# Tiled x and y, and the first norm's vector in the weights, in a two-input encoder trunk

### What does this kernel compute?

```python
def mixer_ab(h, w_in, sgu_gain, w_s, b_s, w_out):
    p = h @ w_in
    u = gelu(p[..., :512]); v = gelu(p[..., 512:1024]); f = p[..., 1024:]
    v = rmsnorm(v per head of 128, sgu_gain)
    s = einsum('hpq,bnqhd->bnphd', w_s, v in chunks of 128) + b_s
    a = u * s
    ff = fftn(f in groups of 128, axes=(sequence, group), norm='ortho').real
    return concatenate([a, ff]) @ w_out
def mixer_c(h, w_in, conv_w, conv_b, w_out):
    gate_b, gate_c, z = split(h @ w_in, 3)
    return (gate_b * dwconv3(gate_c * z, conv_w, conv_b)) @ w_out
def conv_ffn(h, w_up, conv_w, conv_b, w_down):
    g, val = split(dwconv3(h @ w_up, conv_w, conv_b), 2)
    return (silu(g) * val) @ w_down
def trunk(x, ...):
    for l in range(2):
        x = x + (mixer_ab, mixer_c)[l](rmsnorm(x, norm_mix[l]), ...)
        x = x + conv_ffn(rmsnorm(x, norm_ffn[l]), ...)
    return rmsnorm(x, final_norm)
```

### Which lines change?

x and y are laid out tile by tile: in DRAM and in SBUF, a tile is one contiguous run per partition (8 chunks of 411 columns) in place of 8 runs. The prompt's x and y carry the 3 halo columns on each side. The long input's x is loaded in five tiles in place of six. The constants come in three transfers in place of twelve. The vector of norm 4 is multiplied into the weights as they are cast, in two halves, so the norm itself is one product; its chunks are split 5 to VectorE and 3 to GpSimd for the prompt, 2 and 6 for the long input (6 and 2, and 8 and 0, before). The long input's v and u weights are cast in the prompt's last down projection, ahead of the wfT weights. The order of SyncE's queue changes at the start and between the two inputs, as do the places of some casts. The edges of the long input are loaded into HR and not into a staging buffer.

```diff
+HIGH4 = {"p": 5, "s": 2}
+XNEED = [0, 1, 2, 3, 4, 4]
-    xt = {"p": din("xt_p", [128, 8, 2048]), "s": din("xt_s", [128, 8, W])}
+    xt = {s: din("xt_" + s, [128 * 8 * W]) for s in SLABS}
-    X = XR[:, :].rearrange("p (c n) -> p c n", c=8)
+    XT = [XR[:, 8 * t0:8 * (t0 + tn)].rearrange("p (c n) -> p c n", c=8) for t0, tn in TT]
-    EDG = WSTR[:, 2048:3048].rearrange("p (c n) -> p c n", c=8)
+    EDGR = HR[:, 16432:18432].bitcast(F32)
+    EDG = EDGR.rearrange("p (c n) -> p c n", c=8)
-    FRONT_UNITS = {"p": ("wv", "wu", "wf"), "s": ("wfT", "wv", "wu")}
+    FRONT_UNITS = {"p": ("wv", "wu", "wf"), "s": ("wv", "wu", "wfT")}
...
     def sp_program(e):
...
                 if wplan[kk][0][0:2] == ("oab", "s") and kk < wat["oab", "s", 0, 0] + NST:
-                    e.wait_ge(*S_zpm[15])
-                    e.wait_ge(*S_hd["s", 4, 5])
+                    if m < 2:
+                        e.wait_ge(*S_zpm[14 + m])
...
         def x_tile(s, t):
-            if s == "p":
-                t0, tn = TT[t]
-                lo, hi = max(t0, HALO), min(t0 + tn, HALO + 2048)
-                e.dma_start(out=X[:, :, lo:hi], in_=xt[s][:, :, lo - HALO:hi - HALO]).then_inc(S_xin[t].s, 16)
-            else:
-                lo, hi, i0 = uv_cols(s, t)
-                for k, (t0, tn) in enumerate(TT):
-                    if t0 < hi and t0 + tn > lo:
-                        e.wait_ge(*S_yst[k]["p"])
-                e.dma_start(out=X[:, :, lo:hi], in_=xt[s][:, :, lo:hi]).then_inc(S_xin[t].s, 16)
+            lo, n = 128 * 8 * TT[t][0], 8 * TT[t][1]
+            if s == "s":
+                e.wait_ge(*S_yst[t]["p"])
+            e.dma_start(out=XR[:, lo // 128:lo // 128 + n], in_=xt[s][lo:lo + 128 * n].rearrange("(p n) -> p n", p=128)
+                        ).then_inc(S_xin[t].s, 16)
...
-            e.dma_start(out=yout[s][:, :, lo - HALO:hi - HALO], in_=X[:, :, lo:hi]).then_inc(S_yst[t].s, 16)
+            e.dma_start(out=yout[s][lo:lo + 128 * n].rearrange("(p n) -> p n", p=128), in_=XR[:, lo // 128:lo // 128 + n]
+                        ).then_inc(S_yst[t].s, 16)
...
+        for dst, src in [(CON[:, :], con_d[:, :]), (CONB[:, :], conb_d[:, :]), (T1, wsT_d.rearrange("q h p -> q (h p)"))]:
+            e.dma_start(out=dst, in_=src).then_inc(S_const.s, 16)
+        weights_to(2)
         x_tile("p", 0)
-        consts = [...]
-        for dst, src in consts:
-            e.dma_start(out=dst, in_=src).then_inc(S_const.s, 16)
         x_tile("p", 1)
-        weights_to(2)
-        x_tile("p", 2)
-        weights_to(wat["wv", "p", 3] + 1)
-        x_tile("p", 3)
         weights_to(wat["wu", "p", 3])
-        x_tile("p", 4)
+        for t in (2, 3, 4):
+            x_tile("p", t)
+        weights_to(wat["wf", "p", 3])
...
+        edge_in(0)
+        weights_to(wat["wu", "s", 3])
+        store("p", 0)
+        store("p", 1)
+        x_tile("s", 0)
+        store("p", 2)
+        x_tile("s", 1)
         weights_to(wat["wfT", "s", 3])
-        for t in range(4):
-            store("p", t)
-        weights_to(wat["wu", "s", 3])
-        e.wait_ge(*S_wbf[wat["wu", "s", 3]])
-        edge_in(0)
-        x_tile("s", 0)
-        store("p", 4)
-        x_tile("s", 1)
+        store("p", 3)
+        x_tile("s", 2)
         e.wait_ge(*S_wpm[3, 3])
         e.wait_ge(S_zst.s, S_zst.end)
-        for j in range(NPAIR):
-            ...
+        for j in range(3):
+            z_pair(j)
+        store("p", 4)
+        x_tile("s", 3)
+        for j in range(3, NPAIR):
+            z_pair(j)
+            if j == 4:
+                x_tile("s", 4)
...
-            if j in (0, 2, 8, 18):
-                x_tile("s", {0: 2, 2: 3, 8: 4, 18: 5}[j])
...
     def act_program(e):
...
-                e.copy(out=dst, in_=WST[kk % NST][:, 0:n]).then_inc(S_wbf.s, 1)
+                if key[0] in ("wv", "wu", "wf"):
+                    g = 32 + 2 * key[2]
+                    e.activation(out=dst[:, 0:512], in_=WST[kk % NST][:, 0:512], func=AF.Copy, scale=gvec[:, g:g + 1])
+                    e.activation(out=dst[:, 512:1024], in_=WST[kk % NST][:, 512:1024], func=AF.Copy,
+                                 scale=gvec[:, g + 1:g + 2]).then_inc(S_wbf.s, 1)
+                else:
+                    e.copy(out=dst, in_=WST[kk % NST][:, 0:n]).then_inc(S_wbf.s, 1)
...
+                    if c[1] and s == "p" and t == 0:
+                        cast_to(wat["wv", "s", 0] + o)
...
-                if st == ("sq", 4, 2) and s == "p":
-                    cast_to(wat["wu", "p", 3])
+                if s == "p" and st in (("sq", 4, 0), ("sq", 4, 1), ("h", 4, 0, 0)):
+                    cast_to(wat["wv", "p", 0] + {"sq": 2 + 2 * st[2], "h": 7}[st[0]])
+                elif s == "p" and st[0] == "d4" and st[1] in (1, 2) and st[2] == 0:
+                    cast_to(wat["oab", "p", 0, 0] + (1 if st[1] == 1 else 5))
...
-                elif st == ("sq", 4, 0) and s == "s":
-                    e.wait_ge(*S_hd["p", 3, 4])
-                    e.wait_ge(*S_hp["p", 3, 4])
-                    cast_to(wat["wu", "s", 3])
...
     def dve_program(e):
...
             for src, lo, cn, at in norm_parts(s, n, t):
+                R = RS2[ns_no[s, n, t] % 2][:, at:at + cn]
+                if n == 4:
+                    ins = e.tensor_tensor(out=norm_out(s, n, t, c)[:, at:at + cn], in0=src[:, c, lo:lo + cn], in1=R, op=ALU.mult)
...
     def high(s, n):
-        return 8 if (s, n) == ("s", 4) else HC
+        return HIGH4[s] if n == 4 else HC
...
     def pool_program(e):
...
+            if n == 4:
+                e.wait_ge(*S_nrs[s, n, t])
...
+                for src, lo, cn, at in norm_parts(s, n, t):
+                    ins = e.tensor_tensor(out=norm_out(s, n, t, c)[:, at:at + cn], in0=src[:, c, lo:lo + cn],
+                                          in1=RS2[ns_no[s, n, t] % 2][:, at:at + cn], op=ALU.mult)
...
-        e.memset(BIG[:, 0:4, :], 0.0).then_inc(S_pool0.s, 1)
+        e.memset(BIG[:, 0:4, 0:HALO], 0.0).then_inc(S_pool0.s, 1)
+        e.memset(BIG[:, 0:4, W - HALO:W], 0.0).then_inc(S_pool0.s, 1)
...
     def pe_program(e):
...
             if i == 0:
                 h_ready(s, 4, UVN[s][T])
-                e.wait_ge(*S_wbf[wat["wu", s, 3]])
+                e.wait_ge(*S_wbf[wat["wv", s, 3]])
...
+            if (T, o) == (0, 0):
+                e.wait_ge(*S_wbf[wat["wu", s, 3]])
```

More of the change, by code:

```diff
@@ L35 @@
 UVN = {"p": [0, 1, 2, 3, 4, 4], "s": [0, 1, 2, 3, 4, 5]}
+XNEED = [0, 1, 2, 3, 4, 4]
 UVB = {"p": (0, 1, 5, 7), "s": (0, 1)}
 NPAIR = 64
+CONST = [("gvec", 40), ("gain", 4), ("bias", 512), ("ccw", 24), ("ccb", 8), ("fcw", 264), ("fcb", 88), ("mask_p", 48), ("mask_s", 48)]
+NCON = sum(n for _, n in CONST)
 UNITS = {}
@@ L86, in build_program @@
     xe = din("xe_s", [2, 128, 1000])
-    yout = {s: nc.dram_tensor("y_" + s, [128, 8, 2048], F32, kind="ExternalOutput").ap() for s in SLABS}
+    yout = {s: nc.dram_tensor("y_" + s, [128 * 8 * W], F32, kind="ExternalOutput").ap() for s in SLABS}
     Zd = nc.dram_tensor("Z_s", [128, 129, D], BF16).ap()
@@ L119, in build_program @@
     BIG = BR[:, :].rearrange("p (c n) -> p c n", c=8)
-    mask3 = {s: maskt[s][:, 0:48].rearrange("p (c m) -> p c m", c=8) for s in SLABS}
+    mask3 = {s: con["mask_" + s].rearrange("p (c m) -> p c m", c=8) for s in SLABS}
     def bank(b, n=512):
@@ L431, in build_program @@
     every_d = [(g, b) for g in range(4) for b in range(4)]
-    S_const = Sig(nc, "const_in", range(12), 16)
-    S_pool0 = Sig(nc, "pool_memsets", range(6))
+    S_const = Sig(nc, "const_in", range(3), 16)
+    S_pool0 = Sig(nc, "pool_memsets", range(5))
     S_wsT = Sig(nc, "wsT_cast", range(1))
-    S_xin = [Sig(nc, "x_in%d" % t, SLABS if t < 5 else ["s"], 16) for t in range(6)]
+    S_xin = [Sig(nc, "x_in%d" % t, SLABS, 16) for t in range(5)]
     S_edg = Sig(nc, "edges_in", range(2), 16)
@@ L497, in build_program @@
     S_hd = Sig(nc, "h_low_chunks", every_ns)
-    S_hp = Sig(nc, "h_high_chunks", [k for k in every_ns if k[:2] != ("s", 4)])
-    S_hg = Sig(nc, "h_high_gain", [k for k in every("h") if k[3] >= HC and k[:2] != ("s", 4)])
+    S_hp = Sig(nc, "h_high_chunks", every_ns)
+    S_hg = Sig(nc, "h_high_gain", [k for k in every("h") if k[3] >= HC and k[1] != 4])
     S_ug = Sig(nc, "up_g_done", every_up)
@@ L580, in norm_parts @@
         if (s, n) != ("s", 4):
-            return [(X, *TT[t], 0)]
+            return [(XT[t], 0, TT[t][1], 0)]
         lo, hi, i0 = uv_cols(s, t)
-        parts = [(X, lo, hi - lo, i0)]
+        parts = [(XT[k], max(lo, t0) - t0, min(hi, t0 + tn) - max(lo, t0), i0 + max(lo, t0) - lo)
+                 for k, (t0, tn) in enumerate(TT) if t0 < hi and t0 + tn > lo]
         if t == 0:
@@ L705, in cast_to @@
                 if key[0] in ("wv", "wu"):
+                    if key == ("wv", "s", 0):
+                        e.wait_ge(*S_gm["p", 1, NFC - 1, 4])
                     w = 0 if key[0] == "wv" else 1
@@ L809, in v_chunk @@
             e.wait_ge(*S_vm[s, T, i])
```

(31 more changed lines are left out.)

137 lines of the change are left out of this document (62 added, 75 removed).

### Where does the old version spend its time?

The page is one execution under the profiler, slowest core; times in us unless marked ns, Lnnn a source line. Parts: engine busy times, 40 slices in busy tenths (PEclk is TensorE's granted clock), DMA queues, the critical chain, the costliest instruction groups (busy, mean ns, idle before and its releaser), DMA issues.

```text
span 3249.2 us, 59292 instructions; the slowest of 8 cores (3216.8 to 3249.2 us)
## 1 busy us (share of the span) xinstructions
PE 2891.7 (89%) x17700; PEld 1608.6 (50%) x17700; DVE 2132.9 (66%) x3503; ACT 1881.3 (58%) x2697; POOL 1199.9 (37%) x1088
## 2 busy tenths in 40 slices
PE   2789999999989899999818879999999999999994
PEld 1345555554444455555406655555554555555552
DVE  2647768667544776766815437867778557877875
ACT  3446868766565686776624326745645436745742
POOL 2404566665453466666401104312213004312313
PEclk8899999999999999999959989999999999999997
DMA  8022364552455235445496552222221232222117
GB/s 212 27 68 95 129 188 142 172 171 96 136 177 181 89 125 184 145 162 184 81 211 193 167 168 95 81 77 79 71 87 53 69 101 87 72 88 81 67 58 104
DMA packets 140929, 387.51 MB, mean 119 GB/s; under 512 B 13776, under 2 KB 35536, under 8 KB 140496
## 3 DMA queue, kind: packets, MB, share of 16 engines
q1 hardware_dynamic: 103760, 283.03, 29.3%
q10 hardware_dynamic: 36864, 100.68, 9.4%
HBM read 333.33 MB, written 50.33 MB: 118 GB/s over the span
## 4 chain that ended last, share of the span: by engine, by line
PE 66%; DVE 10%; issue 7%; ACT 7%; DMA 6%; POOL 2%; ACTq 1%; SPq 1%; DVEq 0%; POOLq 0%
PE PS L1359 27%; PE PS L1326 24%; PE PS L1375 6%; DVE HR L1011 2%; DMA WSTR<-wpack 2%; PE PS L1544 2%; DVE SCR L1024 2%; DMA Z_s<-SCR 2%; ACT SCR L912 1%; PE PS L1337 1%; DVE SCR L1031 1%; ACT WBFR L714 1%; DMA WBFR<-Z_s 1%; PE PS L1498 1%; PE PS L1394 1%
## 5 line engine op out<-in xcount | busy, mean ns | idle before, releaser
L1359 PE MATMUL PS<-HR,WBFR 128*128 128x413 bf16 (+1 forms) x7040 | 1255.6, 340 | 22.2 <-DVE SCR L1027 19.7
L1359 PEld LDWEIGHTS PS<-HR,WBFR 128*128 128x128 bf16 x7040 | 687.6, 98 | 582.1 <-issue 38.0
L1326 PE MATMUL PS<-BR,WBFR 128*128 128x411 bf16 (+2 forms) x4800 | 866.5, 339 | 47.5 <-ACT WBFR L714 14.5
L1251 POOL TENSOR_TENSOR BR<-SCR 128x411 bf16<-128x411 f32 (+1 forms) x440 | 433.3, 989 | 917.2 <-ACT SCR L743 650.4
L990 DVE TENSOR_TENSOR XR<-PS,XR 128x411 f32<-128x411 f32 (+2 forms) x800 | 459.1, 583 | 364.6 <-PE PS L1326 361.0
L1326 PEld LDWEIGHTS PS<-BR,WBFR 128*128 128x128 bf16 x4800 | 464.2, 98 | 439.9 <-issue 78.2
L714 ACT CAST WBFR<-WSTR 128x1024 bf16<-128x1024 f32 (+1 forms) x408 | 389.6, 988 | 302.2 <-PE PS L1326 260.6
L1271 POOL TENSOR_SCALAR SCR<-SCR,stat 128x1024 bf16<-128x1024 f32 x128 | 365.8, 2858 | 21.9 <-POOL stat L1269 21.9
L1024 DVE SCALAR_TENSOR_TENSOR SCR<-PS,fcw_s,SCR 128x411 f32<-128x411 f32 (+1 forms) x440 | 281.3, 639 | 124.4 <-ACT SCR L781 124.1
L781 ACT ACTIVATE SCR<-PS,fcb_s,fcw_s 128x411 f32<-128x411 f32 (+1 forms) x440 | 303.3, 689 | 96.2 <-PE PS L1359 94.7
L1375 PE MATMUL PS<-HR,WBFR 128*128 128x413 bf16 (+3 forms) x1920 | 349.7, 343 | 9.5 <-DVE XR L990 4.6
(11 more groups left out here) (134 smaller groups left out, 1907.0 us busy)
## 6 DMA issues: line engine op xcount, KB each, us to landing
WSTR<-wpack SPq DMA_DIRECT2D x328, 512.0 KB, 4.4
SCR<-xa_s ACTq DMA_DIRECT2D x128, 512.0 KB, 4.3
WSTR<-wpack SPq DMA_DIRECT2D x96, 384.0 KB, 3.8
Z_s<-SCR ACTq DMA_DIRECT2D x128, 256.0 KB, 3.1
WBFR<-Z_s SPq DMA_DIRECT2D x64, 512.0 KB, 4.9
XR<-xt_s SPq DMA_DIRECT2D x4, 1536.0 KB, 18.3
XR<-xt_p SPq DMA_DIRECT2D x3, 1644.0 KB, 15.3
y_p<-XR SPq DMA_DIRECT2D x3, 1644.0 KB, 30.1
```

What stands on the lines that cost most here:

```text
L1251: e.tensor_tensor(out=BIG[:, i % 8, h0:h0 + nout], in0=SG[m % 2][:, 0:nout], in1=CV[m % 3][:, 0:nout], op=ALU.mult).then_inc(S_gm.s, 1)
L1326: ins = e.matmul(bank(b, tn), lhsT=wslot(wkey)[:, w], rhs=BIG[:, r, t0:t0 + tn], start=(j == 0), stop=(j == len(rows) - 1))
L1359: ins = e.matmul(bank(b, hn), lhsT=wslot(wkey)[:, c * 128:(c + 1) * 128], rhs=H[:, c, h0:h0 + hn], start=(c == 0), stop=(c == 7))
```

### How fast was the old version?

| | |
|---|---|
| three runs, us | 3251.68, 3249.41, 3493.63 (median 3251.68) |
| profiled execution, us | 3250.78, span of the slowest core 3249.2 |
| spans of the 8 cores, us | 3216.8 to 3249.2 |
| granted clock of the 8 cores | 0.96 to 0.969 of full |
| busy us | PE 2891.7, DVE 2132.9, ACT 1881.3, POOL 1199.9 |
| DMA | 387.51 MB, mean 119 GB/s |

### What was predicted before the run?

TensorE was taken to bound the kernel's body (2891.7 of 3249.2 us busy), so its idle stretches count; savings of 20, 10, 35, 8 and 7 us sum to 80, giving 3170 us, range 3138 to 3198.

### Did it help?

The kernel now needs 2.3% less time.

The changed kernel takes 3176.1 us (median) against 3250.6; the ratio is 0.9767, with a 95% interval of 0.9745 to 0.979. That is 76 us of 3250, with 3170 forecast and 3138 to 3198 as the range.

The account below looks back on a forecast made before the run.

Parts of the forecast that it names:

- The total: Whole kernel: all terms together save 80 us, a little over 2%, giving 3170 us.
- The start: Before the first v product: three weights load ahead of x, four casts instead of eight; product near 40, minus 20 us.
- The front of the prompt: Prompt's first products: TensorE's waits for GpSimd's chunks (16.0 us) and the output weight's cast (8.1 us) shrink; minus 10 us.
- Between the inputs: Prompt's end to long input's first v product: earlier casts and x requests put that product at 1668; minus 35 us.
- What was forecast to be given back there: Between the inputs: folded weights' loads queue behind a store and x tile; eight casts delay the square 5 to 10 us.
- The second front: Long input's first products: the 6.3 us wait for the output cast mostly goes, x loads collide less; minus 8 us.
- The tail: After the last norm: 13 KB runs replacing 1.6 KB may save 5 to 10 us of a 28.9 us store; 7 taken.
- The rival: Whole kernel: in-order waits delay prompt norms, x loads bind its front, GpSimd finishes last; about 3270 us (within 2%: 0.24).

### Why was the prediction right on the whole, and where its steps missed?

The main cause of the 76 us is that the stores of y no longer consist of short runs packed into rows of 8192 B, where in four tiles of five every run begins at an odd DRAM address ("odd" is: no multiple of 256 B). With y alone put back to these eight runs of 1.6 KB per partition the changed kernel took 3215.7 us, 44 us more by the ratios (0.9902 against 0.9767). The length of the runs is not what costs: with equally short runs, each at a multiple of 256 B and in rows of 8960 B, it took 3181.2 us (ratio 0.98), and its last store landed 6.6 us after the last norm, where the old form gave 31.5. Most of the rest is the start, 26 us.

- **The total** was forecast as 80 us less and measured as 76 less (3176.1 us against a forecast of 3170). That it came so close is in part luck: two of its terms were too small by 22 us together and three too large by 24.
- **The start** (forecast 20, with the first v product near 40 us): it came at 34.4 and not 60.4, 25.9 us earlier. With the old order of loads and casts put back it came at 51.6, and the first output product was 12.3 us later than with the change. The order gives about half; fewer transfers of constants, x in one run and the earlier cast of the output weight come with the other half, and were not taken apart. Over the eight cores the first v product came at 48.5 to 62.5 us before, so that the slowest core gained more here than most.
- **The front of the prompt** (forecast 10 more): 0.5. Here the step failed that a wait taken from TensorE is time gained. The 16.0 us for GpSimd's chunks and 8.1 us for the output weight vanished. The stretch from the v products to the f products still grew from 98.5 to 103.9 us, since the products then waited 11.3 us for ScalarE's GELU and 16.1 us for VectorE's scaled v. ScalarE's square of the third x tile stands before the first GELU, and that tile had not landed. With the old order at the start that stretch was 97.6 us, 0.9 less than before, though nothing waited for GpSimd there either: 14.3 us went to the scaled v in its place. Only in the stretch behind it, to the output projection, were 5.9 us gained. What folding the norm's vector into the weights gives by itself was not measured.
- **Between the inputs** (forecast 35 from casts moved ahead and x tiles asked for as each store lands, with the new v product at 1668 on the clock of the kernel before; on that clock it came at 1678): 24.9, and not for that reason. This step failed: the order earned nothing. With the old order of loads, stores and casts there, and the new form of y and x, the stretch was 5.0 us shorter than with the change (99.2 against 104.2 us; shorter on every core), and the whole kernel the same within its interval (0.9751 against 0.9767). With the new order and y's old form it was 20 us longer. The prompt's stores land after a median of 9.8 us and not 30.1, and the x tiles that wait for them start that much sooner.
- **What was forecast to be given back there** came: the eight casts in the first down column held up the square, and TensorE stood 12.4 us (forecast 5 to 10). The folded weights' loads, queued behind an x tile, cost it 21.0 us of standing. With three of them loaded ahead of the first store it stood 8.6 us, and the next input's first v product came 8.3 us earlier.
- **The second front** (forecast 8): 3.4. The wait for the output cast, 6.3 us, went as forecast, but the stage is set by the loads of Z_s and by the evictions, whose waits stayed (14.5 and 15.8 us before, 16.9 and 16.1 after).
- **The tail** (forecast 7): 23.6. This is the term that was mis-sized the most, by a wrong reason. The forecast held the run's length to be what costs, and a full queue to be most of the 28.9 us. The queue was full because each store in it was slow: the last store lands in 5.3 us now, and the ones before it have left the queue. Length is not it: short runs at multiples of 256 B, in rows of 8960 B, landed in 6.2 us as the last store. Nor does a gapless place in DRAM help: in the kernel before, with a tile's runs set one behind the other, the stores took 34.8 us and the kernel 3270.2 us, a ratio of 1.0091. Rows of 8192 B are a part of it: with odd runs in rows of 8216 B the stretch after the last norm was 21.5 us and the ratio 0.9861. How the other part divides between the odd start and the missing gap between neighbouring tiles' runs was not separated. The slowest core overstates this term: the tail took 11.6 to 32.7 us over the eight cores before, and 5.7 to 5.9 after.
- **The rival**, that the new waits would eat the gain and leave about 3270 us, fell as to the time. Its waits were real: 33 us of them stood between the inputs, and since the stretch was 5.0 us shorter with the old order, they ate all that the new order brought there. It did not count the quicker stores, which gave about 20 us of that stretch and nearly all of the tail's 23.6.

On addresses, the Trainium skill (DMA: Bandwidth & Descriptors, "How a descriptor splits into AXI transactions") has a transfer cut into pieces of 256 B that begin at multiples of 256 B. When it starts elsewhere, its first piece begins at the multiple below, and the bytes before the start still take time. By that count a run of 1644 B has seven pieces, and at most eight at an odd start; an estimate from the page would be up to a seventh more time. The direction agrees here, the size does not: the stretch after the last norm was 21.5 us with odd runs in rows of 8216 B and 6.6 with runs at multiples of 256 B, with gaps, in rows of 8960 B. The measurement decides.

The Trainium skill (DMA: Bandwidth & Descriptors, "Latency and other measured facts") also tells of rates lost when the rows of the partitions lie a large power of two apart, 512 KiB to 8 MiB, and of 192 B more that did not help at 4 MiB. Here a partition's rows lie 64 KiB apart, and rows of 8216 B add the same 192 B. The direction agrees, and here the 192 B helped: rows of 8192 B took about 13 us more of this kernel's time than rows of 8216 B (ratios 0.9902 and 0.9861, whose intervals overlap), and three stores in flight took 34.8 to 43.6 us over the eight cores, against 22.1 to 29.5.

### What carries over to other kernels?

When a store's time to landing is several times that of a load of the same size, look at how its runs lie in DRAM before you look at their length. Here it nearly cured the stores to put each run at a multiple of 256 B with a gap to its neighbour, in rows that are not 8192 B long; one run per tile on both sides did it fully. A wait that vanishes from TensorE's list is a gain only if the next engine in that chain has time in hand; time the stretch between two products of the same work. When a reordering and a new layout come together, undo each by itself: here the layout had earned what the order seemed to earn. And read a transfer's time on all cores, not on one: a single core suggested a cause that the other seven do not bear out.

### What did the hardware show that I had not expected?

- Three stores of 1.64 MB in flight, all eight cores at it: the last landed after 13.7 to 17.4 us in one run per partition, after 22.1 to 29.5 in runs of 1644 B at odd addresses in rows of 8216 B, and after 34.8 to 43.6 in rows of 8192 B. Inside the kernel the tail after the last norm, over the eight cores, was 5.7 to 5.9, 16.2 to 23.5 and 25.6 to 34.6 us for the same three forms, and 6.6 to 9.0 with short runs at multiples of 256 B in rows of 8960 B.
- A store by itself hides most of this. With all eight cores at it, odd runs took a median of 10.4 us in rows of 8216 and of 10240 B, runs at a multiple of 2048 B in rows of 8192 B took 9.4, and only one odd tile in rows of 8192 B took 14.0, while the next one took 9.8. A test of a transfer has to have the real rows and the real number in flight. Four or eight cores made little difference: 9.2 against 10.4 us in rows of 10240 B.
- An odd start costs a store in long runs little: with 13 KB runs shifted by 4 B it took a median of 6.9 us over the eight cores (5.4 to 9.2), against 6.0 (5.3 to 8.7). In the changed kernel seven of eight runs of a middle tile begin at odd addresses too, but they are 128 to a tile and not 1024.
- What happens to a write that starts at an odd address was not seen. Not tried were short runs at multiples of 256 B in rows of 8192 B inside the kernel, odd runs with a gap between them, and aligned runs out of the old layout of x in SBUF.
